# Prompt attention: row sums from the exponential's accumulator, probabilities scaled in place, values loaded per pair of heads

## The chip, the cores and the metric

The kernel runs on one core of a Trainium2 chip. A core has TensorE (PE; its weight loads are listed as PEld), VectorE (DVE), ScalarE (ACT), GpSimd (POOL) and SyncE (SP), which issues most of the transfers. The metric is the device time of one execution in microseconds (us); less is better.

## What is computed

One inference step of a one-layer decoder, all in fp32: 1024 prompt tokens and 64 sampled ones (8 sequences of 8). The change touches the prompt's sparse attention. Of the reference:

```python
def sparse_attend(q, kg, vg, sel_pos, q_pos, rel_bias):
    logits = jnp.einsum('bthd,btkhd->bthk', q.astype(jnp.float32), kg.astype(jnp.float32)) * (HEAD_DIM ** -0.5)
    dist = q_pos[None, :, None] - sel_pos
    bias = rel_bias[rel_bucket(dist)].astype(jnp.float32)
    logits = logits + jnp.transpose(bias, (0, 1, 3, 2))
    logits = jnp.where((dist >= 0)[:, :, None, :], logits, NEG)
    p = jax.nn.softmax(logits, axis=-1)
    return jnp.einsum('bthk,btkhd->bthd', p.astype(vg.dtype), vg)
```

For each query, `sel_pos` are the 256 keys of highest index score. The kernel doesn't gather them for the prompt: it computes the logits of all keys up to the query and adds a mask of about -1e30 at those not chosen. There are 8 heads of 64.

## The kernel before

It is one program with a hand-written instruction stream per engine, tied by semaphores; no scheduler moves anything. The order of the code in each engine's block is the order in which it works. Stages: projections and index scores, a top-k over them, gated mixing, then the prompt's attention (the stretch from 870 to 1186 us), in which the sampled tokens' key logits are computed along the way; after it the sampled tokens' softmax and values together with the output projection, then the feed-forward.

In the prompt's attention all engines walk through 64 blocks m = (h, i): 8 heads h, and in each 8 blocks i of 128 queries against (i + 1) x 128 keys. Per block:

- TensorE computes the logits of block m + 1 (L1603, and L1609 adds the bias near the diagonal), waits for the exponentials of block m, turns them in pieces of 128x128 (L1639, up to four to a PSUM bank), and after every even block multiplies the turned probabilities of the odd block before it, and of the one before that, by the values: `head_values` (L1622). After block (h, 0) it does so for the last block of head h - 1, eight products.
- VectorE forms a product of gathered keys with a sampled query (L1273, 128x1024), adds mask to logits and takes the row's maximum (L1283; the logits come out negated), and reduces its product (L1287). One such product and reduction per block, for the 64 sampled rows.
- ScalarE takes the exponential with that maximum as bias (L988) and brings the turned probabilities of the block before to SBUF (`evacuate_probs`, L464).
- GpSimd gathers the key rows for the products, two transfers per sampled row (L801, four rows ahead); SyncE loads the sampled query to all partitions (L610) and each head's values (`load_head`, L599).

The softmax's division is done last. `vone` holds for each of two heads the values in columns 0 to 63 and ones in columns 64 to 127, so a value product writes the head's result to partitions 0 to 63 of PSUM banks 6 and 7 and the row sums, 64 times over, to partitions 64 to 127. VectorE's `normalise(h - 1)` (L1258, L1259), called after the second block of head h, takes the reciprocal of 64x1024 sums and multiplies. Banks 6 and 7 serve one head at a time: the value products of head h wait for `s_po` >= h, the end of that product.

Of the kernel before, what the change touches and what calls it, by code (L numbers as in the profile page):

```python
# [67 lines left out]
def program(nc, io):  # L68
    ctx = ExitStack()
    with ctx:  # L70
# [5 lines left out]
        def sem(name):  # L76
            return ctx.enter_context(nc.semaphore(name))
# [10 lines left out]
        def view(name, cols, off=0):  # L88
            return arena[:, at[name] + off:at[name] + off + cols]
# [83 lines left out]
        int_b = view("lists", TOPK, 9 * TOPK)  # L173
        idx4 = view("small", 8).bitcast(I32).rearrange("p (s c) -> p s c", s=4)
        sel_new = view("small", ST, 8)
# [22 lines left out]
        pT = view("iqT", NT * SEQ).rearrange("p (k q) -> p k q", k=NT)  # L198
        rl = view("iqT", SEQ, NT * SEQ)
        vone = arena[:, at["z"]:at["z"] + 2 * NT * P].rearrange("p (s k n) -> p s k n", s=2, k=NT)  # L200
        bn = view("wd", 2 * P * H).rearrange("p (h u) -> p h u", h=H)
# [129 lines left out]
        s_qr = [sem(f"query_row_loaded{i}") for i in range(4)]  # L331
        s_ic = sem("value_rows_numbered")
        s_rs = sem("root_step")
# [5 lines left out]
        s_nbT = sem("own_bias_turned")  # L339
        s_E = sem("prompt_exp_done")  # L340
        s_T = sem("prompt_probs_turned")
        s_Te = sem("prompt_probs_evacuated")
# [151 lines left out]
        def _(sp):  # L494
# [100 lines left out]

            def load_head(h):
                if h >= 2:
                    sp.wait_ge(s_pv, (h - 1) * (NT // 2))
                sp.dma_start(vone[:, h % 2, :, 0:HD],  # L599
                             io["v_p"][0, 0, :, h, :].rearrange("(k p) d -> p k d", p=P)).then_inc(s_vo[h % 2], 16)  # L600

            for s in range(3):
                sp.wait_ge(s_zs[s], 16 * sum(1 for k in zstores if n_of(*k) % 3 == s))
            load_head(0)
            load_head(1)
            for h in range(H):
                for r in range(h * 8, h * 8 + 8):
                    if r >= 4:
                        sp.wait_ge(s_kd, r - 3)
                    sp.dma_start(qrow[:, r % 4, :], q_dram[r:r + 1, :].partition_broadcast(P)).then_inc(s_qr[r % 4], 16)  # L610
                    if r % 8 == 3 and 0 < h < H - 1:
                        load_head(h + 1)

# [81 lines left out]
        def _(pool):  # L695
# [95 lines left out]
            for s in range(3):  # L791
                pool.wait_ge(s_zs[s], 16 * sum(1 for k in zstores if n_of(*k) % 3 == s))
            for s in range(2):
                link(nc.gpsimd.memset(vone[:, s, :, HD:P], 1.0))
            nc.gpsimd.memset(ones, 1.0).then_inc(s_built, 1)
# [70 lines left out]
        def _(act):  # L866
# [114 lines left out]


            m = g = 0
            for h in range(H):
                for i in range(NT):
                    act.wait_ge(s_L, m + 1)
                    l = rb[:, m % 2, 0:(i + 1) * P]
                    nc.scalar.activation(l, l, ACT.Exp, scale=-1.0, bias=neg_max[:, m % 2:m % 2 + 1]).then_inc(s_E, 1)  # L988
                    m += 1
                    if i:  # L990
                        g = evacuate_probs(act, h, i - 1, g)
                g = evacuate_probs(act, h, NT - 1, g)


# [99 lines left out]
        def _(dve):  # L1094
            step = [0]

            def link(ins):
                step[0] += 1
                ins.then_inc(s_dve, 1)
                dve.wait_ge(s_dve, step[0])  # L1100
# [152 lines left out]

            def normalise(h):

                dve.wait_ge(s_pv, (h + 1) * (NT // 2))
                up, dn = ps[HD:P, 6:8, :].rearrange("p a n -> p (a n)"), ps[0:HD, 6:8, :].rearrange("p a n -> p (a n)")
                link(nc.vector.reciprocal(rl[0:HD, :], up))  # L1258
                nc.vector.tensor_tensor(mixT[(h % 2) * HD:(h % 2 + 1) * HD, PAIRS + h // 2, 0:SEQ], dn, rl[0:HD, :], ALU.mult).then_inc(s_po, 1)  # L1259
                dve.wait_ge(s_po, h + 1)  # L1260

            dve.wait_ge(s_topk, NT - 2)
            m = 0
            for h in range(H):
                for i in range(NT):
# [11 lines left out]
                    if m >= 2:  # L1277
# [10 lines left out]
                                            AX_X, ALU.add).then_inc(s_kd, 1)  # L1288
                    if h and i == 1:
                        normalise(h - 1)  # L1290
            normalise(H - 1)

# [143 lines left out]
        def _(pe):  # L1436
# [176 lines left out]
            def head_values(h, i):  # L1613

                if i == 1:
                    pe.wait_ge(s_vo[h % 2], 16 * (h // 2 + 1))
                    if h:
                        pe.wait_ge(s_po, h)
                pe.wait_ge(s_Te, turned_after(h * NT + i))
                for k in range(i + 1):  # L1620
                    a, e = max(i - 1, k) * P, (i + 1) * P
                    ins = nc.tensor.matmul(ps[:, 6 + a // 512, a % 512:a % 512 + e - a], vone[:, h % 2, k, :], pT[:, k, a:e],  # L1622
                                           start=(k == 0), stop=(k == i), skip_group_check=True)
                ins.then_inc(s_pv, 1)
# [5 lines left out]
            for m in range(H * NT):  # L1630
                h, i = divmod(m, NT)
                if m + 1 < H * NT:
                    logits(m + 1)
                pe.wait_ge(s_E, m + 1)
                for blocks in probs_groups(i):
# [167 lines left out]
```

## Time and profile before

| | us |
|---|---|
| median of 3 runs | 2275.02 |
| lowest, highest | 2273.69, 2275.46 |
| the profiled execution: its own time | 2272.99 |
| the profiled execution: its span | 2271.2 |

The busy time of the span by engine: PE 1855.6, DVE 1291.8, ACT 546.4, POOL 438.4 us. These are means over stages with different limits, so the rows further down are from the one stage that the change touches. The page cuts the span into 40 slices of 56.8 us; in the six slices of this stage (the 16th to the 21st) the granted TensorE clock, in tenths, reads 7, 8, 7, 8, 7, 8. "Granted clock" 1.00 is 2.4 GHz and 0.50 is 1.2 GHz.

### The profile page before, as it was taken

What the parts mean: (1) busy time and instruction counts of PE and PEld (TensorE: products, weight loads), DVE (VectorE), ACT (ScalarE), POOL (GpSimd) and SP (SyncE); (2) the same over time, 40 slices, a digit from 0 to 9 for tenths busy, and PEclk for the clock granted to TensorE, in tenths of its full rate; (3) what the DMA queues carried; (4) which work ended last, traced back from release to release, by engine and by line L of the source; (5) the groups of instructions that cost most, each with busy time, mean ns of one, the idle gap of its engine ahead of it and who ended that gap; (6) DMA issues with size and microseconds to landing.
All of it is one profiled execution on the core that took longest, in us unless ns stands there. A gap on an engine that the chain in (4) does not pass through costs nothing.

```text
span 2271.2 us, 23503 instructions
## 1 busy us (share of the span) xinstructions
PE 1855.6 (82%) x7856; PEld 1296.9 (57%) x7856; DVE 1291.8 (57%) x1803; ACT 546.4 (24%) x908; POOL 438.4 (19%) x556
## 2 busy tenths in 40 slices
PE   5998999999820008787867887899999999899997
PEld 5544444444310006564542323899999999887865
DVE  2047999999999976888872013333332333344444
ACT  2144222210110002232320112332332332233333
POOL 2000000002810005554545770000000000000000
PEclk6899999999965557787878998899999999999999
DMA  3201123131000026555549771111111111334433
GB/s 126 59 0 51 37 50 97 57 89 17 3 0 0 0 60 194 165 168 161 170 131 299 229 226 52 38 46 46 37 47 46 44 49 37 143 130 124 157 115 112
DMA packets 154702, 205.07 MB, mean 90 GB/s; under 512 B 57331, under 2 KB 105820, under 8 KB 154496
## 3 DMA queue, kind: packets, MB, share of 16 engines
q1 hardware_dynamic: 131376, 131.10, 19.0%
q0 software_dynamic: 22240, 72.12, 10.7%
q10 hardware_dynamic: 1024, 1.05, 0.1%
q8 instruction: 35, 0.57, 0.1%
q14 instruction: 27, 0.22, 0.0%
HBM read 187.26 MB, written 16.80 MB: 90 GB/s over the span
## 4 chain that ended last, share of the span: by engine, by line
PE 55%; DVE 30%; POOL 5%; issue 4%; ACT 2%; DMA 2%; DVEq 2%; SPq 1%; ACTq 0%; POOLq 0%
PE ps L1725 23%; PE ps L1756 12%; DVE arena L1167 7%; DVE arena L1164 6%; POOL arena L801 4%; PE ps L1460 4%; PE ps L1603 4%; DVE arena L1185 3%; DVE arena L1188 3%; DVE arena L1183 3%; PE ps L1622 3%; DVE arena L1258 2%; PE ps L1639 2%; PE ps L1495 2%; PE ps L1609 2%
## 5 line engine op out<-in xcount | busy, mean ns | idle before, releaser
L1725 PE MATMUL ps<-hT_part,ffn_weight_parts 128*128 128x364 f32 (+1 forms) x3168 | 529.9, 330 | 4.7 <-DVE ffn_weight_parts L1373 4.7
L1725 PEld LDWEIGHTS ps<-hT_part,ffn_weight_parts 128*128 128x128 f32 x3168 | 529.6, 189 | 4.9 <-issue 4.9
L1460 PE MATMUL ps<-arena 128*128 128x512 f32 (+3 forms) x1008 | 411.3, 570 | 6.8 <-ACT arena L891 3.6
L1460 PEld LDWEIGHTS ps<-arena 128*128 128x128 f32 (+1 forms) x1008 | 188.5, 205 | 218.1 <-issue 217.9
L1756 PE MATMUL ps<-w_down_parts,gated_parts 128*128 128x512 f32 (+1 forms) x1188 | 277.0, 396 | 15.0 <-DVE arena L1426 9.1
L1756 PEld LDWEIGHTS ps<-w_down_parts,gated_parts 128*128 128x128 f32 (+1 forms) x1188 | 220.3, 186 | 71.4 <-issue 16.0
L801 POOL DMA_INDIRECT arena<-in_cache_k,arena x128 | 164.2, 1283 | 356.8 <-DVE arena L1235 211.3
L1412 DVE TENSOR_TENSOR w_down_parts<-arena,w_down_parts 128x1024 fp32r<-128x1024 f32 x66 | 80.9, 1225 | 160.6 <-ACT gated_parts L1079 160.6
L1579 PE MATMUL ps<-arena 64*128 64x64 f32 x4 | 0.7, 325 | 204.0 <-DVE arena L1233 204.0
L1167 DVE MATCH_REPLACE8 arena<-arena 128x384 f32<-128x384 f32 (+2 forms) x192 | 165.7, 876 | 0.0
L1164 DVE MAX8 arena<-arena 128x8 f32<-128x384 f32 (+2 forms) x192 | 155.5, 879 | 9.9 <-issue 9.8
L1387 DVE TENSOR_SCALAR arena<-arena 128x1024 f32 (+3 forms) x44 | 22.9, 562 | 233.8 <-ACT arena L1054 233.8
L801 POOL DMA_INDIRECT arena<-in_cache_v,arena x128 | 124.5, 972 | 75.5 <-issue 39.3
L1672 PE MATMUL ps<-arena 128*128 128x512 f32 (+1 forms) x288 | 130.9, 609 | 0.0
L1579 PEld LDWEIGHTS ps<-arena 64*128 64x128 f32 x4 | 0.5, 210 | 204.2 <-DVE arena L1233 204.2
L988 ACT ACTIVATE arena<-arena 128x128 f32<-128x128 f32 (+3 forms) x64 | 49.6, 775 | 280.0 <-DVE arena L1283 280.0
L1077 ACT ACTIVATE w_down_parts<-arena 128x1024 fp32r<-128x1024 f32 x66 | 69.9, 1060 | 172.6 <-PE ps L1756 172.6
L1331 DVE TENSOR_TENSOR arena<-ps,arena 128x1024 f32<-128x1024 f32 (+1 forms) x9 | 11.0, 1224 | 171.4 <-PE ps L1672 171.4
L846 POOL COPY arena<-arena 128x2 f32 (+1 forms) x22 | 5.1, 234 | 497.1 <-DVEq L1392 497.1
L1603 PE MATMUL ps<-arena 64*128 64x512 f32 (+2 forms) x192 | 99.1, 633 | 1.4 <-DVE arena L1248 1.4
L1672 PEld LDWEIGHTS ps<-arena 128*128 128x128 f32 (+1 forms) x288 | 52.4, 187 | 79.8 <-issue 78.0
L1639 PE MATMUL ps<-arena 128*128 128x128 f32 x288 | 53.0, 321 | 48.7 <-ACT arena L988 48.4
(236 smaller groups left out, 2206.6 us busy)
## 6 DMA issues: line engine op xcount, KB each, us to landing
arena<-in_w_down SPq DMA_DIRECT2D x66, 512.0 KB, 3.6
arena<-sampled_queries SPq DMA_DIRECT2D x64, 256.0 KB, 3.6
arena<-in_w_in SPq DMA_DIRECT2D x6, 2048.0 KB, 8.0
arena<-in_w_gate SPq DMA_DIRECT2D x22, 512.0 KB, 3.8
arena<-in_w_up SPq DMA_DIRECT2D x22, 512.0 KB, 3.8
arena<-in_cache_idx_k SPq DMA_DIRECT2D x256, 32.0 KB, 1.7
arena<-in_x_prompt SPq DMA_DIRECT2D x8, 512.0 KB, 4.7
arena<-in_w_o SPq DMA_DIRECT2D x2, 2048.0 KB, 14.8
```

The lines of the kernel that those rows point to most:

```text
L801: pool.indirect_dma_start(out=dst[:, c * W:(c + 1) * W], out_offset=None, in_=cache[0].rearrange("n p h d -> (n p) (h d)"), in_offset=bass ...
L1077: nc.scalar.activation(d_parts[:, s, 0, :], d_raw[:, raw_slot, :], ACT.Copy)
L1164: nc.vector.max(eight, sc)
L1167: nc.vector.match_replace(sc, eight, sc, TAKEN)
L1183: nc.vector.max(m8, sc)
L1412: nc.vector.tensor_tensor(d_parts[:, s, 1, :], d_raw[:, raw_slot, :], d_parts[:, s, 0, :].bitcast(F32), ALU.subtract)
L1460: ins = nc.tensor.matmul(ps[0:r, bank_of(n), 0:width], xT[:, k, t * P:t * P + r], w[:, k, :], start=(k == 0), stop=(k == KD - 1))
L1603: nc.tensor.matmul(o[:, 0:e - a], qT[lo:lo + HD, h // 2, i * P:(i + 1) * P], kT[lo:lo + HD, h // 2, a:e], start=True, stop=True)
L1639: ins = nc.tensor.transpose(ps[:, 4 + g % 2, (k % 4) * P:(k % 4 + 1) * P], rb[:, m % 2, k * P:(k + 1) * P], ident)
L1672: ins = nc.tensor.matmul(ps[0:r, bank + half, :], mixT[:, k, t * P:t * P + r], wo[:, k, half * 512:(half + 1) * 512], start=(k == 0), stop ...
L1725: ins = nc.tensor.matmul(ps[:, 3 * w + g, 0:e - a], w_parts[w][:, i, k * P:(k + 1) * P], hT[j][k][:, a:e], start=(k + n == 0), stop=(k + n ...
L1756: ins = nc.tensor.matmul(ps[0:r, 2 * j + half, :], a_parts[:, s, x, j * P:j * P + r], d_parts[:, s, y, half * 512:(half + 1) * 512], start ...
```

## The change

- The exponential (now L993) also writes the row's sum of exponentials, into one of two columns `sums`.
- VectorE, after its reduction, waits for that, takes the reciprocal of the 128x1 sums (L1292) and scales the block's exponentials in place by it (L1293). TensorE turns a block after that (`s_N`) and no longer right after the exponential (`s_E`).
- The ones beside the values go, and `normalise` with them. A value product has 64 columns of weights instead of 128, and writes to partitions 0 to 63 for even heads and 64 to 127 for odd ones, so banks 6 and 7 hold two heads. ScalarE's `place_heads` (L984) copies a finished head to its place, after block (h, 1)'s exponential and the evacuation behind it.
- Values are loaded for two heads at once (`load_pair`), in four loads.

```diff
-            def load_head(h):
-                if h >= 2:
-                    sp.wait_ge(s_pv, (h - 1) * (NT // 2))
-                sp.dma_start(vone[:, h % 2, :, 0:HD],
-                             io["v_p"][0, 0, :, h, :].rearrange("(k p) d -> p k d", p=P)).then_inc(s_vo[h % 2], 16)
+            def load_pair(c):
+                if c >= 2:
+                    sp.wait_ge(s_pv, (c - 1) * NT)
+                sp.dma_start(v_pair[:, c % 2, :, :],
+                             io["v_p"][0, 0, :, 2 * c:2 * c + 2, :].rearrange("(k p) h d -> p k (h d)", p=P)).then_inc(s_vo[c % 2], 16)
...
-                    if r % 8 == 3 and 0 < h < H - 1:
-                        load_head(h + 1)
+                    if r % 8 == 3 and h in (2, 4):
+                        load_pair(h // 2 + 1)
...
-            for s in range(2):
-                link(nc.gpsimd.memset(vone[:, s, :, HD:P], 1.0))
...
+            def place_heads(h):
+
+                act.wait_ge(s_pv, (h + 1) * (NT // 2))
+                r = slice((h % 2) * HD, (h % 2 + 1) * HD)
+                nc.scalar.activation(mixT[r, PAIRS + h // 2, 0:SEQ], ps[r, 6:8, :].rearrange("p a n -> p (a n)"), ACT.Copy).then_inc(s_po, 1)
...
+                    if m >= 2:
+                        act.wait_ge(s_N, m - 1)
                     l = rb[:, m % 2, 0:(i + 1) * P]
-                    nc.scalar.activation(l, l, ACT.Exp, scale=-1.0, bias=neg_max[:, m % 2:m % 2 + 1]).then_inc(s_E, 1)
+                    nc.scalar.activation(l, l, ACT.Exp, scale=-1.0, bias=neg_max[:, m % 2:m % 2 + 1],
+                                         accum_out=sums[:, m % 2:m % 2 + 1]).then_inc(s_E, 1)
...
+                    if h and i == 1:
+                        place_heads(h - 1)
                 g = evacuate_probs(act, h, NT - 1, g)
+            place_heads(H - 1)
...
-                    if h and i == 1:
-                        normalise(h - 1)
-            normalise(H - 1)
+                    dve.wait_ge(s_E, m)
+                    k = (m - 1) % 2
+                    link(nc.vector.reciprocal(inv[:, k:k + 1], sums[:, k:k + 1]))
+                    nc.vector.tensor_scalar(l, l, inv[:, k:k + 1], None, ALU.mult).then_inc(s_N, 1)
...
-                    pe.wait_ge(s_vo[h % 2], 16 * (h // 2 + 1))
-                    if h:
-                        pe.wait_ge(s_po, h)
+                    pe.wait_ge(s_vo[c % 2], 16 * (c // 2 + 1))
+                    if h >= 2:
+                        pe.wait_ge(s_po, h - 1)
...
-                    ins = nc.tensor.matmul(ps[:, 6 + a // 512, a % 512:a % 512 + e - a], vone[:, h % 2, k, :], pT[:, k, a:e],
+                    ins = nc.tensor.matmul(ps[r, 6 + a // 512, a % 512:a % 512 + e - a], v_pair[:, c % 2, k, r], pT[:, k, a:e],
...
-                pe.wait_ge(s_E, m + 1)
+                pe.wait_ge(s_N, m + 1)
```

VectorE in the second block of the second head, before. ISA is the addition of the mask with the maximum, and the read of its result; in brackets are the semaphores that a row waits for.

```order
L1273 SCALAR_TENSOR_TENSOR arena<-arena 128x1024 [waits key_dots_done,query_row_loaded1,rows_gathered1]
L1283 ISA arena<-ps,arena 128x256 [waits prompt_probs_turned,prompt_logits_done]
L1283 ISA arena 128x1
L1287 TENSOR_REDUCE arena<-arena 128x2x8 [waits key_products_done]
L1258 RECIPROCAL arena<-ps 64x1024 [waits prompt_heads_done]
L1259 TENSOR_TENSOR arena<-ps,arena 64x1024 [waits dve_step]
L1273 SCALAR_TENSOR_TENSOR arena<-arena 128x1024 [waits query_row_loaded2,key_dots_done,rows_gathered2,prompt_heads_normalised]
```

The same place of VectorE after the change:

```order
L1274 SCALAR_TENSOR_TENSOR arena<-arena 128x1024 [waits key_dots_done,query_row_loaded1,rows_gathered1]
L1284 ISA arena<-ps,arena 128x256 [waits prompt_probs_turned,prompt_logits_done]
L1284 ISA arena 128x1
L1288 TENSOR_REDUCE arena<-arena 128x2x8 [waits key_products_done]
L1292 RECIPROCAL arena<-arena 128x1 [waits prompt_exp_done]
L1293 TENSOR_SCALAR arena<-arena 128x256 [waits dve_step]
L1274 SCALAR_TENSOR_TENSOR arena<-arena 128x1024 [waits key_dots_done,query_row_loaded2,rows_gathered2]
```

The wait for eight value products (`prompt_heads_done`) has left VectorE; a wait for the block's own exponential has come in every block.

ScalarE from the end of the first head on, after the change; L993 is the exponential, L463 brings turned probabilities to SBUF, L984 is `place_heads`.

```order
L463 ACTIVATE arena<-ps 128x4x128 [waits prompt_probs_turned] x2
L993 ACTIVATE arena<-arena 128x128 [waits prompt_probs_normed,prompt_logits_masked]
L993 ACTIVATE arena<-arena 128x256 [waits prompt_probs_normed,prompt_logits_masked]
L463 ACTIVATE arena<-ps 128x128 [waits prompt_probs_turned,prompt_heads_done]
L984 ACTIVATE arena<-ps 64x1024 [waits prompt_heads_done]
L993 ACTIVATE arena<-arena 128x384 [waits prompt_probs_normed,prompt_logits_masked]
```

`prompt_heads_done`, here for all of the first head's value products, now stands on ScalarE ahead of the third block's exponential; before, L988 of 128x384 followed L464 directly.

## Rows read from the trace of the kernel before

**Rows 1.** Busy time by stretch: PE, PEld, DVE, ACT, POOL; clock, DMA share, GB/s.
```profile
872.00:1186.00 314.00, 257.31 (x950) 170.74 (x949) 257.46 (x272) 86.56 (x161) 162.50 (x128) 0.79 0.54 163
```

**Rows 2.** Chain of waits, one head: start, length in us, what.
```profile
904.62 6.57 DVE arena L1258
...
911.21 1.23 DVE arena L1259
...
914.86 0.90 PE ps L1639 x3
...
940.21 3.26 PE ps L1622 x16
...
943.49 6.57 DVE arena L1258
```

**Rows 3.** Busy time by stretch, the same columns, within that head.
```profile
908.00:913.00 5.00, 0.00 (x0) 0.00 (x0) 4.93 (x3) 0.00 (x0) 0.00 (x0) 0.71 0.54 182
...
923.00:928.00 5.00, 5.00 (x16) 3.55 (x15) 3.33 (x5) 1.48 (x3) 2.87 (x3) 0.59 0.63 200
```

**Rows 4.** Waits, 820 to 1500 us: total, times, longest in us.
```profile
DVE arena L1283 <- PE ps L1609: 33.7, 25, 2.8
```

**Rows 5.** Chain of waits, the stage's end.
```profile
1178.44 6.57 DVE arena L1258
...
1186.29 1.24 DVE arena L1295
```

**Rows 6.** VectorE in order of time: start, length in us, instruction.
```profile
876.92 1.23 DVE L1273 SCALAR_TENSOR_TENSOR arena<-arena 128x1024 f32<-128x1024 f32 x1
...
879.89 1.23 DVE L1273 SCALAR_TENSOR_TENSOR arena<-arena 128x1024 f32<-128x1024 f32 x1
...
894.32 1.23 DVE L1273 SCALAR_TENSOR_TENSOR arena<-arena 128x1024 f32<-128x1024 f32 x1
...
896.61 1.22 DVE L1287 TENSOR_REDUCE arena<-arena 128x16 f32<-128x1024 f32 x1
897.95 1.23 DVE L1273 SCALAR_TENSOR_TENSOR arena<-arena 128x1024 f32<-128x1024 f32 x1
```

**Rows 7.** Groups by line and shape: count, busy us, mean ns, idle before.
```profile
L1186 DVE COPY arena<-arena 128x8 f32 x32 | 5.5, 172 | 0.0
L1283 DVE DVE_READ_ACCUMULATOR2_ANT arena<- 128x1 f32 x64 | 5.3, 83 | 0.0
L1147 DVE TENSOR_SCALAR arena<-arena 128x1024 f32<-128x1024 f32 x1 | 0.8, 753 | 0.5 <-ACT arena L930 0.5
L1147 DVE TENSOR_SCALAR arena<-arena 128x384 f32<-128x384 f32 x1 | 0.4, 421 | 32.4 <-ACT arena L930 32.4
...
L988 ACT ACTIVATE arena<-arena 128x1024 f32<-128x1024 f32 x8 | 9.2, 1149 | 14.7 <-DVE arena L1283 14.7
L1007 ACT ACTIVATION_READ_ACCUMULATOR arena<-arena 128x1 f32 x8 | 1.5, 185 | 0.0
```

**Rows 8.** The value loads' issue, and their median us to landing.
```profile
842.66 3.70 SPq L599 DMA_DIRECT2D arena<-out_v_p  x2
arena<-out_v_p SPq DMA_DIRECT2D x2, 256.0 KB, 11.7
```

**Rows 9.** GpSimd in order of time, and a scaling beside later gathers.
```profile
933.29 1.91 POOL L801 DMA_INDIRECT arena<-in_cache_k,arena  x1 [2.24 <-DVE arena L1287]
935.50 0.95 POOL L801 DMA_INDIRECT arena<-in_cache_k,arena  x1 [0.30 <-issue]
L1337 DVE TENSOR_SCALAR arena<-arena 128x1024 f32<-128x1024 f32 x8 | 6.1, 762 | 2.1 <-DMA residual<-arena 2.1
```

**Rows 10.** Busy time by stretch where TensorE multiplies with 64 columns; the instruction's group.
```profile
1396.00:1402.00 6.00, 6.00 (x12) 1.93 (x12) 0.53 (x1) 0.00 (x0) 0.00 (x0) 0.53 0.02 4
1402.00:1408.00 6.00, 6.00 (x16) 1.91 (x15) 0.00 (x0) 0.00 (x0) 0.00 (x0) 1.00 0.00 0
L1672 PE MATMUL ps<-arena 128*64 128x512 f32 x32 | 16.6, 684 | 0.0
```

More of the change, by code:

```diff
@@ L173, in program @@
         int_b = view("lists", TOPK, 9 * TOPK)
-        idx4 = view("small", 8).bitcast(I32).rearrange("p (s c) -> p s c", s=4)
         sel_new = view("small", ST, 8)
@@ L198, in program @@
         pT = view("iqT", NT * SEQ).rearrange("p (k q) -> p k q", k=NT)
-        rl = view("iqT", SEQ, NT * SEQ)
-        vone = arena[:, at["z"]:at["z"] + 2 * NT * P].rearrange("p (s k n) -> p s k n", s=2, k=NT)
+        v_pair = arena[:, at["z"]:at["z"] + 2 * NT * P].rearrange("p (s k n) -> p s k n", s=2, k=NT)
+        sums, inv = view("small", 2), view("small", 2, 2)
         bn = view("wd", 2 * P * H).rearrange("p (h u) -> p h u", h=H)
@@ L331, in program @@
         s_qr = [sem(f"query_row_loaded{i}") for i in range(4)]
-        s_ic = sem("value_rows_numbered")
         s_rs = sem("root_step")
@@ L340, in program @@
         s_E = sem("prompt_exp_done")
+        s_N = sem("prompt_probs_normed")
         s_T = sem("prompt_probs_turned")
@@ L593, in _ @@
                              .partition_broadcast(BUCKETS)).then_inc(s_db, 16)
-            def load_head(h):
-                if h >= 2:
-                    sp.wait_ge(s_pv, (h - 1) * (NT // 2))
-                sp.dma_start(vone[:, h % 2, :, 0:HD],
-                             io["v_p"][0, 0, :, h, :].rearrange("(k p) d -> p k d", p=P)).then_inc(s_vo[h % 2], 16)
+            def load_pair(c):
[3 more added lines that the diff above has]
+                             io["v_p"][0, 0, :, 2 * c:2 * c + 2, :].rearrange("(k p) h d -> p k (h d)", p=P)).then_inc(s_vo[c % 2], 16)
             for s in range(3):
                 sp.wait_ge(s_zs[s], 16 * sum(1 for k in zstores if n_of(*k) % 3 == s))
-            load_head(0)
-            load_head(1)
+            load_pair(0)
+            load_pair(1)
             for h in range(H):
@@ L1252, in _ @@
             sampled_bias()
[L1254 to L1260, printed above, removed]
             dve.wait_ge(s_topk, NT - 2)
@@ L1613, in head_values @@
             def head_values(h, i):
+                c, r = h // 2, slice((h % 2) * HD, (h % 2 + 1) * HD)
                 if i == 1:
-                    pe.wait_ge(s_vo[h % 2], 16 * (h // 2 + 1))
-                    if h:
-                        pe.wait_ge(s_po, h)
+                    pe.wait_ge(s_vo[c % 2], 16 * (c // 2 + 1))
+                    if h >= 2:
+                        pe.wait_ge(s_po, h - 1)
                 pe.wait_ge(s_Te, turned_after(h * NT + i))
```

## Prediction, made before the changed kernel ran

> **What bounds the kernel now.** I read the page's busy times and slices, then the busy times of each engine in the prompt-attention stretch, then the chain of waits there, and last the single instructions of one head. From 872 to 1186 us TensorE and VectorE are each busy for 257 of 314 us, at a mean granted clock of 0.79 [rows 1]: neither sets the pace alone. The chain shows why. Per head it is TensorE's work, then `normalise`: a reciprocal of 6.57 us and a product of 1.23 us on VectorE, and TensorE's next piece follows only at 914.86, 10.2 us after the last value product [rows 2]. In that time VectorE does nothing for the next logits, so TensorE has no probabilities to turn, and L1622 of the next head would have to wait for the same result anyway.
>
> A second cost hides behind this. TensorE stood idle, and its clock fell: 0.71 on average from 908 to 913 means full speed for 2.1 us and half speed after 910.1; 0.59 from 923 to 928 means that full speed came back at 927.1 [rows 3]. TensorE worked from 914.86 to 927.1, 12.3 us, at 1.2 GHz, and then at 2.4 GHz. VectorE waits for logits in this part; all its waits for L1609 are 33.7 us, 4.2 a head [rows 4].
>
> A head takes (1178.44 - 904.62) / 7 = 39.1 us [rows 2, 5]. The stage is the first ten blocks up to the first `normalise`, seven heads, and the last `normalise`, 1178.44 to 1186.29, 7.85 us [rows 5].
>
> **What goes.** Eight reciprocals and eight products, 7.8 us each time, on the chain. Two memsets on GpSimd that fill the ones beside the values: nothing, that engine waits there. The value products keep their number and their columns and only write 64 rows instead of 128: I take their time as unchanged.
>
> **What VectorE gets.** Per block of 128 queries a reciprocal of 128x1 and a scaling of 128 x n in place. A scaling by a column took 753 ns at 1024 columns and 421 at 384 [rows 7]; on the line through these (0.52 ns a column, 288 ns at 128) the eight widths of a head add up to 4.16 us. A 128x1 reciprocal from SBUF is not in the trace: not less than the accumulator's read, 83 ns, not more than a 128x8 copy, 172 ns [rows 7]. I take 172, the nearer kind, and 30 ns at each of two joints: 8 x 0.23 = 1.8 us a head.
>
> VectorE must now also wait for the exponential. In the last block the reduction began at 896.61 and takes 1.22 us [rows 6]; the exponential starts about 0.1 us after it and takes 1.15, and reading its accumulator adds 0.19 [rows 7]. So it is late by about 0.25 us at 1024 columns, by 0.15 at 896, and hidden below: 0.3 us a head. What is queued behind this wait is VectorE's next key product; TensorE waits for the scaled block.
>
> Undisturbed, a block took VectorE 2.97 us at 384 columns and 3.63 at 1024 [rows 6]; on that line eight blocks take 25.4. VectorE's new head is 25.4 + 4.2 + 1.8 + 0.3 = 31.7 us. That is a floor.
>
> **What TensorE needs.** It is busy 257.3 / 8 = 32.2 us a head [rows 1]. The 12.3 us at half clock are worth 6.15 at full clock, so a head is 26.1 us of work at 2.4 GHz. At full clock throughout VectorE is the bound, 31.7. If the clock stays low for the same part of the work (6.15 of 26.1, 24%), that part costs 12.3 instead of VectorE's 7.5, and a head is 31.7 - 7.5 + 12.3 = 36.5. The long idle goes, which speaks for the first; TensorE will wait a little in every light block, which speaks for the second. I take the middle, 34.1.
>
> **The other edits.** ScalarE takes over the evacuation (64x1024, about 1.15 us by the 1024-column exponential, [rows 7]); it is off the chain as long as ScalarE is ready for the next exponential (see rivals). Since odd and even heads go to different halves of the partitions, L1622's wait is for the head before last: nothing. The loads by pairs are four of 512 KB instead of eight of 256 KB; the first, issued at 843 us, took 11.7 us to land [rows 8], and its first use comes in the third block, after 876.92 [rows 6]: even doubled it is covered. Later pairs have more than a head's time. SyncE waits for `s_pv` only twice, with query rows behind it that are four blocks ahead: nothing.
>
> **The sum.** First part: nine blocks that are each 0.79 us longer (6.3 / 8): +7.1, less about 1 that VectorE waits for logits there now: +6. Seven heads: 7 x (34.1 - 39.1) = -35. Last piece: 1.15 for 7.85: -6.7. The softmax's first three additions on VectorE no longer wait for the last head: about -1. Together -37. On the execution of the profile (2273.0 us, span 2271.2) that gives 2236; on the median, 2275.0, it gives 2238. What follows, from the second group of sampled values on, hangs on the same event and moves as a block.
>
> **Rivals.**
> A. The clock stays up and VectorE sets the pace: 31.7 a head, or 30.5 with a reciprocal of 83 ns and joints that cost nothing. Sum: 7 x -7.4 to -8.6, +6 or +5, -6.7, -1: 2214 to 2221. For it: no idle of 10 us is left. Against: thin stretches.
> B. The new wait on ScalarE. `place_heads` stands ahead of the third block's exponential and waits for the eight value products, 3.26 us at full clock [rows 2], so 6.5 at half, then 1.15. VectorE reaches that block about 5 us after the first block is scaled: hidden at full clock, some 3 us late at half. With that in each head: 37 a head, 2275 - 15 + 6 - 7.7 = 2258.
> C. GpSimd becomes the bound. A gather that begins with VectorE's product of two SBUF operands took 1.91 us, the other one 0.95 [rows 9]: 3.5 us a row with two gaps of 0.3. If the scaling holds it up just as long as it runs, a row is 3.5 + 0.5 = 4.0 to 4.2, 32 to 34 a head: a floor just under my forecast, and with the cold clock on top some 36, 2251. The Trainium skill (SBUF — State Buffer, Who interferes with whom) says that a scaling of this kind uses a port pair that GpSimd shares, and that whichever comes second waits. The trace agrees for the two-operand product (1.91 against 0.95). For VectorE as the one held up it hardly does: 762 ns beside gathers, 753 without [rows 7, 9].
> D. Slower: TensorE's clock doesn't come up at all. Every block now has a wait for VectorE, and value products use half the columns. At 1.2 GHz throughout a head is 26.1 x 2 = 52 us: 7 x 13, and about 15 in the first part: 2370. It decides below a mean clock of 26.1 / 39.1 = 0.67 in the stretch. Against: products with 64 columns alone brought the clock from 0.53 to 1.00 at 1402 us [rows 10], so narrow columns are no hindrance.
> E. It doesn't do what it says: the chain turns from `normalise` to the eight scalings with their waits and a head stays at about 39: 2270 to 2279. VectorE would have to lose 7 us a head beyond the 31.7, and no row shows that.
>
> **How the numbers follow.** Forecast (33 to 35.5 a head) 0.52; A 0.15; B or C 0.17; E 0.05; D 0.11. The range leaves out D and E, and reaches from A's low end to just past B: 2214 to 2262. A measurement of this kernel can tell about 0.2%, 4.5 us, from no change. Faster: forecast, A, B and C, 0.84; same 0.05; slower 0.11.
>
> **What would show it.** Right: no VectorE instruction over 2 us in the stretch; a head of 33 to 35.5 us; scalings of 0.29 to 0.75 us; VectorE busier than TensorE there; mean clock above 0.75. Wrong: TensorE busy through the stretch at a clock under 0.67 (D); VectorE's logits waiting for ScalarE's evacuation in each head's third block (B); VectorE's key product waiting for gathers, which it hardly does now (C); or a reciprocal of 128x1 far over 0.17 us.

## The result

| | before | after |
|---|---|---|
| median, us (4 runs each, one chip) | 2275.24 | 2208.96 |
| lowest, highest of after | | 2203.61, 2211.73 |
| the profiled execution: its own time | 2272.99 | 2211.73 |
| the profiled execution: its span | 2271.2 | 2210.0 |

After takes 0.9707 of the time of before (95% interval 0.9685 to 0.973): 66 us less by the medians, 61 by the two profiled executions. The forecast was 2238, with a range from 2214 to 2262. The sign was right, and the gain was some 1.8 times the 37 us forecast, 5 us outside the range.

Busy time by stretch of the prompt's attention after the change, which answers to [rows 1] and has its columns: PE, PEld, DVE, ACT, POOL; granted clock, DMA share, GB/s.

```profile
882.00:897.00 15.00, 15.00 (x38) 8.38 (x37) 11.37 (x19) 4.27 (x10) 7.18 (x7) 0.51 0.62 179
...
897.00:1125.00 228.00, 209.20 (x881) 117.69 (x880) 210.17 (x350) 92.79 (x213) 120.10 (x113) 0.99 0.64 196
```

From 897 us on TensorE has full speed nearly all the time (0.99; before, 0.79 over the stage), and both engines are busy for 92% of it. The first head is still slow: half speed until about 897 us.

The chain of waits over the heads (start, length, what), which answers to [rows 2] and [rows 5]. L1625 is the value product, L984 `place_heads`, L1307 the softmax's fourth addition, which was L1305 in before.

```profile
909.92 3.38 PE ps L1625 x16
...
940.11 3.38 PE ps L1625 x16
...
971.81 3.38 PE ps L1625 x16
...
1122.94 3.47 PE ps L1625 x16
...
1126.43 1.02 ACT arena L984
...
1128.94 1.08 DVE arena L1307
```

A head is 940.11 - 909.92 = 30.2 us where it was 39.1. Two of the seven are 31.7, as 971.81 - 940.11, and the last is 28.9, so the mean is (1122.94 - 909.92) / 7 = 30.4. By pieces: the first head's last value products end at 913.30, and in before `normalise` began at 904.62: +8.7. Seven heads: 7 x (30.4 - 39.1) = -60.8. From the last head's value products to that addition it is 1128.94 - 1126.41 = 2.5 us; in before the same row of the chain reads

```profile
1189.23 1.08 DVE arena L1305
```

and 1189.23 - 1178.44 is 10.8: -8.3. Together -60.4 of the 61.2 by which the spans differ; the other 0.8 us lie elsewhere.

VectorE in order of time in after: the wait in a head's third block, and one whole block of 640 columns. L1274 is the key product, L1284 mask and maximum, L1288 the reduction, L1292 the reciprocal of 128x1, L1293 the scaling.

```profile
914.81 0.56 DVE L1284 CUSTOM_DVE_ANT_0 arena<-ps,arena 128x384 f32<-128x384 f32 x1 [1.07 <-PE ps L1611]
...
920.41 1.22 DVE L1274 SCALAR_TENSOR_TENSOR arena<-arena 128x1024 f32<-128x1024 f32 x1
...
922.29 1.21 DVE L1288 TENSOR_REDUCE arena<-arena 128x16 f32<-128x1024 f32 x1
923.42 0.15 DVE L1292 RECIPROCAL arena<-arena 128x1 f32<-128x1 f32 x1
923.61 0.55 DVE L1293 TENSOR_SCALAR arena<-arena 128x640 f32<-128x640 f32 x1
924.08 1.22 DVE L1274 SCALAR_TENSOR_TENSOR arena<-arena 128x1024 f32<-128x1024 f32 x1
```

VectorE has one wait for TensorE in this head, 1.07 us for the third block's logits, which follow the eight last value products of the head before on TensorE. Without it a head is 30.2 - 1.1 = 29.1 us of VectorE's work, with 0.17 us in it that the last block waits for its exponential. The reciprocal starts 1.13 us after the reduction does, before that has ended, and the next key product starts before the scaling has ended.

The waits of the whole stage (total, times, longest), which answer to [rows 4], and the new groups:

```profile
PE ps L1642 <- DVE arena L1293: 17.7, 41, 1.0
DVE arena L1284 <- PE ps L1611: 16.3, 13, 2.6
ACT arena L984 <- PE ps L1625: 14.3, 8, 3.5
```
```profile
L798 POOL DMA_INDIRECT arena<-in_cache_k,arena x120 | 128.2, 1069 | 118.7 <-DVE arena L1288 98.2 <-issue 20.5
...
L1292 DVE RECIPROCAL arena<-arena 128x1 f32<-128x1 f32 x64 | 10.0, 156 | 2.0 <-ACT arena L993 1.4
...
L1293 DVE TENSOR_SCALAR arena<-arena 128x1024 f32<-128x1024 f32 x8 | 6.0, 754 | 0.3
...
L1293 DVE TENSOR_SCALAR arena<-arena 128x128 f32<-128x128 f32 x8 | 2.3, 287 | 0.3
```

TensorE waits for VectorE 41 times, never over 1.0 us. VectorE's waits for logits fell from 33.7 to 16.3 us. ScalarE waits in `place_heads`, and nothing waits for ScalarE there.

### The profile page after: what moved, and what is told of

It reads as the page before. It is cut to its first block, busy times and chain, and to the rows that moved or that the text cites. A ratio compares the mean times of both kernels' runs of the same rounds, so it can differ in the third digit from the quotient of the medians.

```text
span 2210.0 us, 23735 instructions
## 1 busy us (share of the span) xinstructions
PE 1832.0 (83%) x7856; PEld 1255.7 (57%) x7856; DVE 1263.0 (57%) x1915; ACT 560.5 (25%) x980; POOL 411.1 (19%) x554
## 4 chain that ended last, share of the span: by engine, by line
PE 50%; DVE 34%; POOL 5%; issue 5%; ACT 2%; DMA 2%; DVEq 2%; SPq 1%; ACTq 0%; POOLq 0%
PE ps L1728 24%; PE ps L1759 13%; DVE arena L1176 8%; DVE arena L1173 6%; POOL arena L798 4%; PE ps L1462 4%; DVE arena L1194 3%; DVE arena L1197 3%; DVE arena L1192 3%; DVE arena L1274 2%; PE ps L1625 2%; DVE arena L1288 2%; PE ps L1497 2%; DVE arena L1284 2%; PE ps L1675 1%
## 5 line engine op out<-in xcount | busy, mean ns | idle before, releaser
L798 POOL DMA_INDIRECT arena<-in_cache_k,arena x128 | 137.5, 1075 | 335.1 <-DVE arena L1244 214.3
L993 ACT ACTIVATE arena<-arena 128x128 f32<-128x128 f32 (+3 forms) x64 | 49.6, 775 | 203.1 <-DVE arena L1284 203.1
L1401 DVE TENSOR_TENSOR arena<-arena,ps 128x364 f32 (+2 forms) x66 | 33.2, 530 | 99.8 <-PE ps L1728 73.0
L888 ACT ACTIVATE arena<-ps 128x512 f32<-128x512 f32 (+1 forms) x36 | 21.5, 596 | 264.5 <-PE ps L1462 264.5
```

The source lines that it names most:

```text
L798: pool.indirect_dma_start(out=dst[:, c * W:(c + 1) * W], out_offset=None, in_=cache[0].rearrange("n p h d -> (n p) (h d)"), in_offset=bass ...
```

## The experiments

Two theories had to be told apart. The first: in before a long reciprocal on VectorE stopped TensorE, and the granted clock behind the stop cost more time on top; with the stop gone VectorE sets the pace, at 29 us a head. The rival: the clock is no part of it, or TensorE sets the pace. All ratios are to the kernel before, run beside each on the same chip, with 95% intervals; a head is given as most of a kernel's seven show it.

| kernel | a head, us | median, us | ratio |
|---|---|---|---|
| before | 39.1 (mean; 38.7 to 39.9) | 2274 to 2278 | 1 |
| after, again | 30.2 | 2213.55 | 0.9717 [0.9701, 0.9734] |
| no_reciprocal | 27.6 | 2191.69 | 0.9603 [0.9571, 0.9635] |
| long_idle | 40.9 | 2284.32 | 1.0018 [1.0001, 1.0036] |
| short_idles | 36.9 to 37.8 | 2262.48 | 0.9921 [0.9891, 0.9951] |
| no_scaling | 27.3 | 2191.87 | 0.9629 [0.961, 0.9647] |
| joint_back | 31.0 | 2217.34 | 0.9741 [0.9722, 0.976] |
| diag_dve | 31.7 | 2222.64 | 0.9765 [0.9748, 0.9783] |
| diag_act | 31.7 | 2219.07 | 0.9761 [0.9738, 0.9785] |
| act_tail | 31.0 | 2224.36 | 0.9761 [0.9732, 0.979] |
| head_loads | 30.2 | 2212.09 | 0.9715 [0.9696, 0.9735] |
| inverse_spread | 29.6 | 2205.08 | 0.9701 [0.9687, 0.9714] |
| inverse_later | 28.8 | 2199.20 | 0.9663 [0.9646, 0.968] |

### The stop and the clock

The kernel before without its long reciprocal (no_reciprocal):

```diff
-                link(nc.vector.reciprocal(rl[0:HD, :], up))
-                nc.vector.tensor_tensor(mixT[...], dn, rl[0:HD, :], ALU.mult).then_inc(s_po, 1)
+                nc.vector.tensor_scalar(mixT[...], dn, 0.125, None, ALU.mult).then_inc(s_po, 1)
```

> The kernel before, with the reciprocal of 64x1024 left out: `normalise` multiplies the head's sums by a constant, so the division is left out. It keeps the chain (eight value products, then VectorE, then TensorE's next piece), shorter by 6.57 us a head. Theory (the long stop of TensorE is what lowers its clock): a stop of 10.2 - 6.6 = 3.6 us is short enough, the clock stays up, VectorE's 25.4 + 1.3 = 26.7 or TensorE's 26.1 with some waits set the pace, a head is 28 to 30 instead of 39.1: 7 x -9 to -11, and 6.6 in the last piece: 2190 to 2205. Rival (the clock falls all the same): only the chain's own 8 x 6.6 = 53 goes: 2218 to 2226.

This kernel leaves the division out; only its time is of use. Measured: 2191.69 us, as the theory had it, with heads of 27.6, so more than the chain's own 53 us went: 83 from before's 2275, 87 from the 2278 of before beside it. The first line is from the chain of waits, as is the second; the third is busy time by stretch, over one head.

```profile
910.67 3.26 PE ps L1621 x16
...
938.28 3.26 PE ps L1621 x16
```
```profile
938.00:965.60 27.60, 26.66 (x120) 17.55 (x120) 25.48 (x34) 10.74 (x20) 20.44 (x17) 1.00 0.80 239
```

The clock is 1.00 for the whole head, with the ones still beside the values, so the narrower value products of the changed kernel are not needed to bring it up. The expectation misjudged the stop, though. TensorE in order of time in before shows it:

```profile
904.51 0.91 PE L1603 MATMUL ps<-arena 64*128 64x384 f32 x2
...
907.25 0.70 PE L1609 MATMUL ps<-arena 128*128 128x256 f32 x2
914.86 0.90 PE L1639 MATMUL ps<-arena 128*128 128x128 f32 x3 [6.92 <-ACT arena L988]
```

While `normalise` ran from 904.62 on, TensorE had logits left for two blocks and worked until 907.95. It stood idle for 6.9 us, not 10.2; and without the reciprocal it has no stop over 0.8 us, where 3.6 was expected. What a stop of 3.6 us does to the clock was therefore not tried.

The changed kernel with a needless reciprocal on VectorE after the second block of a head (long_idle), and with the same time in pieces after every block (short_idles):

```diff
+                    if h and i == 1:          # long_idle
+                        link(nc.vector.reciprocal(filler[0:HD, :], view("score", SEQ, ...)[0:HD, :]))
...
+                    if h and m < H * NT:      # short_idles
+                        link(nc.vector.reciprocal(filler[0:HD, 0:P], view("score", P, ...)[0:HD, :]))
```

> The changed kernel with a reciprocal of 64x1024 that nobody needs put on VectorE after the second block of each head but the first, where `normalise` was; it waits for nothing. VectorE's head becomes 29.0 + 6.6 = 35.6 us. Theory (a stop of several us lowers TensorE's clock, and the time at half clock costs more than the stop): a head is 37 to 40 instead of 30.4, 2255 to 2276, with VectorE waiting for logits after each stop as before. Rival (the clock is no part of it): VectorE's time alone, 35.6 to 36 a head, 2245 to 2249.

> The same time of VectorE in eight pieces: a needless reciprocal of 64x128, about 0.82 us, after every block's scaling but those of the first head. VectorE's head is again 29.0 + 6.6 = 35.6. Theory (the length of the stop matters): TensorE's stops are one or two us each, the clock stays above 0.9 and a head is 35.6 to 36: 2245 to 2249, and below the kernel with the one long reciprocal by 8 to 25. Rival: as long as that one, within 4 us; or the clock falls in the many short stops, above it.

Measured: 2284.32 and 2262.48 us. Both lie above what the theory gave, the first by 8 us. VectorE in order of time in long_idle, one row of TensorE, then the busy time by stretch:

```profile
912.75 6.54 DVE L1296 RECIPROCAL arena<-arena 64x1024 f32<-64x1024 f32 x1
...
928.73 0.82 DVE L1285 CUSTOM_DVE_ANT_0 arena<-ps,arena 128x640 f32<-128x640 f32 x1 [1.44 <-PE ps L1614]
...
933.59 0.96 DVE L1285 CUSTOM_DVE_ANT_0 arena<-ps,arena 128x768 f32<-128x768 f32 x1 [1.10 <-PE ps L1614]
...
940.04 1.09 DVE L1285 CUSTOM_DVE_ANT_0 arena<-ps,arena 128x896 f32<-128x896 f32 x1 [2.44 <-PE ps L1614]
...
953.61 6.54 DVE L1296 RECIPROCAL arena<-arena 64x1024 f32<-64x1024 f32 x1
```
```profile
922.74 0.90 PE L1645 MATMUL ps<-arena 128*128 128x128 f32 x3 [5.83 <-DVE arena L1294]
```
```profile
920.00:926.00 6.00, 3.26 (x8) 1.75 (x9) 5.93 (x12) 2.17 (x6) 2.20 (x3) 0.53 0.39 94
926.00:932.00 6.00, 6.00 (x16) 3.50 (x14) 4.52 (x8) 1.40 (x3) 2.96 (x3) 0.50 0.58 172
```

A head is 953.61 - 912.75 = 40.9 us. VectorE's own work is 29.1 + 6.6 = 35.7; the rest is its waits for logits, 1.44 + 1.10 + 2.44 = 5.0, and they lie behind a stop of 5.8 us, from whose end on TensorE is busy without a pause to past 940 us. It runs at half speed there until about 937 us (0.50 up to 936, 0.65 from 936 to 938, then 1.00); the longest wait, up to 940.04, comes just behind that. No run has such a stop without the fall, so that the 5 us are the clock's is read from these rows and not shown by a run of its own. This is the picture of before, made again in the changed kernel, and nearly its time (0.2% above). So here VectorE's reciprocal cost a head its own length and 5 us more.

The pieces in short_idles take 0.94 us each and not 0.82. VectorE at the ends of one of its heads and its one wait between them, then the busy time by stretch within that head:

```profile
982.85 0.75 DVE L1294 TENSOR_SCALAR arena<-arena 128x1024 f32<-128x1024 f32 x1
...
1012.66 1.09 DVE L1285 CUSTOM_DVE_ANT_0 arena<-ps,arena 128x896 f32<-128x896 f32 x1 [0.82 <-PE ps L1614]
...
1020.61 0.76 DVE L1294 TENSOR_SCALAR arena<-arena 128x1024 f32<-128x1024 f32 x1
```
```profile
996.00:1002.00 6.00, 6.00 (x19) 3.65 (x17) 5.90 (x9) 1.19 (x3) 4.21 (x4) 0.53 0.57 191
1002.00:1008.00 6.00, 6.00 (x14) 3.29 (x14) 5.93 (x11) 1.55 (x4) 4.14 (x3) 0.50 0.55 178
```

The head is 1020.61 - 982.85 = 37.8 us: VectorE's own 29.1 + 8 x 0.97 = 36.9 (0.97 from the start of a piece to that of the key product behind it), and a wait of 0.8. Two of the heads after the first have no such wait and are 36.9. VectorE does 1.2 us a head more here than in long_idle, and a head is 3.1 to 4.0 us shorter. But the theory is only half right: the clock falls here too (0.53, 0.50), behind stops of TensorE of no more than 1.5 us, and the run is 13 us above what was expected, half of it the size of the pieces (55 x 0.12 = 7). The fall costs 0.8 us a head and not 5.0, because VectorE is busy for 5.9 of 6 us under it and has its logits nearly in time. So by these two runs what a fall costs depends on whether the other engine needs TensorE's work just then.

### Who sets the pace

The changed kernel without reciprocal and scaling (no_scaling), and with VectorE's wait put back (joint_back):

```diff
-                    dve.wait_ge(s_E, m)       # no_scaling
-                    k = (m - 1) % 2
-                    link(nc.vector.reciprocal(inv[:, k:k + 1], sums[:, k:k + 1]))
-                    nc.vector.tensor_scalar(l, l, inv[:, k:k + 1], None, ALU.mult).then_inc(s_N, 1)
...
-                pe.wait_ge(s_N, m + 1)
+                pe.wait_ge(s_E, m + 1)
```
```diff
+                    dve.wait_ge(s_kd, r + 1)  # joint_back
                     dve.wait_ge(s_E, m)
```

> The changed kernel without reciprocal and scaling: TensorE turns the exponentials as they are, so the prompt's attention is left without its division. Theory (VectorE sets the pace): VectorE falls to 25.4 us a head, below TensorE's 26.1 at full clock, and with waits of 1.4 as now a head is 27 to 28 instead of 30.4: 7 x -2.4 to -3.4, and about 4 less in the first part: 2181 to 2188. Rival (TensorE and its clock set the pace already): within 5 us of 2209. A third: with less slack TensorE waits more and the clock falls: above 2209.

> The changed kernel, with one wait added: VectorE's reciprocal waits for the end of the reduction ahead of it, as the key product did before. Theory (VectorE sets the pace, and the scaling was cheaper than predicted because the small reciprocal starts while the reduction drains, 1.13 us after its start instead of 1.35): +0.22 us in every block that doesn't wait for its exponential anyway, 6 of 8, and part of that lost in waits for logits: +6 to +12 us on 2209, so 2215 to 2221, and the gap from the reduction's start to the reciprocal's reads 1.3 to 1.4. Rival (the block is cheap for another reason, or VectorE is not what sets the pace): within 3 us of 2209.

Without the scaling, and so without the division: 2191.87, 17 to 22 us below the two medians of after, with most heads 27.3. One head, busy time by stretch:

```profile
940.00:967.30 27.30, 26.08 (x116) 15.43 (x117) 23.77 (x33) 12.28 (x28) 20.25 (x16) 1.00 0.79 245
```

With VectorE's work gone the pace falls until TensorE is the bound: busy 26.1 of 27.3 us at a clock of 1.00. So VectorE did set the pace in after, with 2.9 us a head to gain. That is less than the 3.7 us by which VectorE's work shrank, hence 2192 and not 2181 to 2188. The edit also lets TensorE turn a block right after its exponential, so by itself it doesn't tell VectorE's work from the longer way to the turning; joint_back and short_idles, which only add to VectorE, lengthen a head by nearly what they add, and do.

With the wait back: 2217.34, heads of 31.0. VectorE's block of 640 columns in joint_back, to be held against the same block of after above:

```profile
956.11 1.21 DVE L1274 SCALAR_TENSOR_TENSOR arena<-arena 128x1024 f32<-128x1024 f32 x1
...
957.99 1.21 DVE L1288 TENSOR_REDUCE arena<-arena 128x16 f32<-128x1024 f32 x1
959.23 0.16 DVE L1293 RECIPROCAL arena<-arena 128x1 f32<-128x1 f32 x1
...
959.91 1.21 DVE L1274 SCALAR_TENSOR_TENSOR arena<-arena 128x1024 f32<-128x1024 f32 x1
```

The reciprocal starts 1.24 us after the reduction instead of 1.13, and the block takes 3.80 instead of 3.67: 0.13 us, six tenths of the 0.22 expected, and the gap stays under the 1.3 to 1.4 expected. Eight such blocks, less 0.1 us of waiting, come to about the 0.8 us by which a head grew. The time is 4 to 8 us above after's two medians; the intervals overlap with both, so it is the rows that show this cost rather than the time.

### Other ways to divide

In diag_dve TensorE's transpose becomes a product with the identity scaled by the reciprocals, so that VectorE scales 128 columns in every block; in diag_act ScalarE builds that matrix; in act_tail ScalarE scales the exponentials of the last four blocks of a head.

```diff
-                        ins = nc.tensor.transpose(ps[...], rb[:, m % 2, k * P:(k + 1) * P], ident)
+                        ins = nc.tensor.matmul(ps[...], rb[:, m % 2, k * P:(k + 1) * P], row_scale[:, m % 2, :], start=True, stop=True)
...
-                    nc.vector.tensor_scalar(l, l, inv[:, k:k + 1], None, ALU.mult).then_inc(s_N, 1)
+                    nc.vector.tensor_scalar(row_scale[:, k, :], ident, inv[:, k:k + 1], None, ALU.mult).then_inc(s_N, 1)
```

> The changed kernel, but the division rides on the turning: VectorE multiplies the 128x128 identity by the reciprocals (one instruction of 128 columns in every block, instead of the scaling of 128 to 1024), and TensorE multiplies the block by that in place of the transpose. Theory: VectorE's head is 25.4 + 8 x 0.11 = 26.3 us, TensorE's work is the same in number and columns, a head is 27.5 to 28.5, 2185 to 2193. Rival: a product costs TensorE more than a transpose of the same size; with 36 of them a head at 0.1 us more, 29.7 + waits, 2205 or more.

> As the kernel with the scaled identity, but ScalarE scales the identity, right after its exponential, once VectorE has the reciprocal. Theory (VectorE sets the pace): VectorE loses only the reciprocal, which takes the joint's place, 25.4 us a head; TensorE gets the block 0.3 to 0.5 us later through ScalarE; a head 27 to 28.5, 2181 to 2193. Rival: the longer way exponential, reciprocal, scaled identity ends last in the light blocks and TensorE waits for it in each: 8 x 0.5 more, 2200 to 2215.

> The changed kernel, but in the last four blocks of every head (640 to 1024 columns are 128 x 5 to 8) ScalarE scales the exponentials, once VectorE has the reciprocal. VectorE loses 0.55, 0.62, 0.69 and 0.75 us a head: 29.0 - 2.6 = 26.4, about TensorE's 26.1. Theory (VectorE sets the pace, ScalarE has room): a head 27.5 to 28.5, 2188 to 2196. Rival (ScalarE is slower at it, 1.15 against 0.75 us at 1024 columns, and TensorE waits for it in the wide blocks): 2203 or more.

All three have medians above after's two: 2222.64, 2219.07, 2224.36. For act_tail the intervals just touch (0.9732 against 0.9734), and its rows say more: its heads are 31.0, and two of the seven, with a fall of the clock each, 34.2 and 32.6. In diag_dve and act_tail the rival held; diag_act missed both, since its cause was that of diag_dve (TensorE is busy 31.1 of 31.7 us there too). In diag_dve, the group of the turning, and one head by stretch:

```profile
L1643 PE MATMUL ps<-arena 128*128 128x128 f32 x565 | 79.0, 287 | 2.8 <-DVE arena L1294 2.3
```
```profile
945.00:976.70 31.70, 31.29 (x156) 20.31 (x155) 27.05 (x48) 12.71 (x29) 15.40 (x17) 1.00 0.70 215
```

The 288 transposes have become 565 records of the same size (576 in diag_act, and some can be missing from a trace). A product in fp32 takes two where a transpose takes one; 36 more a head at some 0.11 us (16 records of it take 1.80 us in the chain) are 4 us, and TensorE is the bound at 31.3 of 31.7 us. In act_tail VectorE's work fell as meant (26.5 of 31.0 us), but TensorE now waits for ScalarE; TensorE's waits and VectorE's:

```profile
DVE arena L1287 <- PE ps L1618: 28.9, 21, 2.7
...
PE ps L1652 <- ACT arena L465: 8.5, 9, 1.0
PE ps L1652 <- ACT arena L997: 8.2, 7, 1.2
```

L997 is the scaling, L465 the evacuation queued behind it. TensorE's lost 2 us a head come back as VectorE's waits for logits, 28.9 us in all (13.0 in after over the same stretch).

### The loads by pairs

```diff
-                sp.dma_start(v_pair[:, c % 2, :, :], ...)
+                for j in range(2):
+                    sp.dma_start(v_pair[:, c % 2, :, j * HD:(j + 1) * HD], ...)
```

> The changed kernel with one part undone: each pair's values come in two loads of 256 KB, one per head. Theory (the loads are covered by at least a block): within 3 us of the changed kernel in the same call. Rival (bytes per packet matter, 256 instead of 512, beside the gathers): 4 us slower or more.

> The changed kernel once more, beside the two that follow: 2203 to 2212 by the runs so far, heads of 30.2 us, with one or two of 31.7 where the granted clock fell once.

2212.09 beside 2213.55: no difference, as predicted. The changed kernel itself came at 2213.55, just over the 2203 to 2212 expected of it.

### A version that beats both

no_reciprocal says that the chain of before was not the fault, only the price of its reciprocal. So the old order with a cheap division (inverse_spread), and then `normalise` moved behind the next key product (inverse_later):

```diff
+                nc.vector.reciprocal(inv[:, h % 2, :], sums[:, h % 2, :]).then_inc(s_R, 1)
...
+                for i in range(NT):
+                    ins = nc.tensor.matmul(ps[HD:P, 6 + i // 4, ...], inv[:, h % 2, i:i + 1].to_broadcast([P, HD]), ident, start=True, stop=True)
...
+                nc.scalar.activation(rl[0:HD, :], ps[HD:P, 6:8, :].rearrange("p a n -> p (a n)"), ACT.Copy).then_inc(s_rl, 1)
...
-                link(nc.vector.reciprocal(rl[0:HD, :], up))
```
```diff
+                    if h and i == 2:          # inverse_later, ahead of the mask
+                        normalise(h - 1)
...
-                    if h and i == 1:
-                        normalise(h - 1)
```

> The kernel before with its chain kept, but the division made cheap: the exponential's accumulator gives the row sums, VectorE takes one reciprocal of 128x8 per head, TensorE spreads it over 64 partitions by eight products with the identity (16 passes of 128 columns), ScalarE copies that to SBUF under the last value products, and `normalise` is one product of 64x1024 as before. Theory (what the reciprocal of 6.57 us cost was VectorE's time and the clock behind a long stop; a stop of some 3.6 us costs no clock): VectorE 25.4 + 1.2 + 0.2 = 26.8, TensorE 26.1 + 16 x 0.115 = 27.9, a head 28.5 to 29.5, that is 0.9 to 1.9 above the kernel without the reciprocal: 2199 to 2207, below the changed kernel by 2 to 10. Rival (the spreading and its copy lengthen the stop, and the clock falls again): heads of 33 or more, 2225 and up.

> The kernel with the spread inverses, with VectorE's `normalise` moved by one instruction: after the key product of the third block and no longer ahead of it. VectorE waits 2.8 us a head there for the value products (the product of 64x1024 at 937.53), and the next logits are ready about 0.2 us after that product ends. Theory (VectorE's wait can be filled: the key product of 1.23 us needs nothing of TensorE): the addition of the mask in the third block begins 0.9 to 1.0 us earlier, 29.57 - 0.95 = 28.6 a head, 7 x -0.95 = 6 to 7 us less than 2205: 2196 to 2201. Rival (TensorE sets the pace of that head, and the logits come no earlier): within 2 us of 2205.

Measured: 2205.08 and 2199.20, both within the times of their theories. The product of `normalise` on VectorE, first in inverse_spread, then twice in inverse_later:

```profile
937.53 1.22 DVE L1276 TENSOR_TENSOR arena<-ps,arena 64x1024 f32<-64x1024 f32 x1 [2.79 <-PE ps L1642]
```
```profile
943.56 1.22 DVE L1276 TENSOR_TENSOR arena<-ps,arena 64x1024 f32<-64x1024 f32 x1 [1.44 <-PE ps L1642]
...
972.31 1.22 DVE L1276 TENSOR_TENSOR arena<-ps,arena 64x1024 f32<-64x1024 f32 x1 [1.44 <-PE ps L1642]
```

The wait of 2.79 us shrank to 1.44, and a head to 972.31 - 943.56 = 28.8 us. Whether inverse_spread beats after can't be told by the times, as their intervals overlap (its heads are 29.6 against 30.2); inverse_later does, by 0.4 to 0.7%, with intervals apart.

## Why the prediction was wrong

The mechanism and the sign were right: the reciprocal on the chain went, TensorE's long stop with it, and the clock came up. The size was off, in these steps.

1. **The step that failed: "I take the middle, 34.1."** The head was weighed between 31.7 (full clock, VectorE sets the pace) and 36.5 (half clock for as much of the work as before). The case was the first, rival A's, which had a chance of 0.15: the granted clock is 0.99 from 897 us on. That is 7 x 2.4 = 17 of the 26 us missing in the seven heads. [rows 10] spoke for it, and the waits of a light block, which spoke against it, never exceed 1.0 us. What had been read from the chain [rows 2] as a stop of 10.2 us was one of 6.9 us: the chain shows what ended last, not what TensorE did meanwhile.

2. **The term that was mis-sized: VectorE's "31.7 us. That is a floor."** It measured 29.1, and a head took 30.2. The added work was put at 4.16 + 1.8 + 0.3 = 6.3 us and cost 29.1 - 25.4 = 3.7. The scalings were right to the hundredth (754 and 287 ns at the ends, 4.16 us for the eight), the reciprocal nearly (156 ns for 172). Wrong were the joints: 30 ns each, for which no row was given, were added to the length, as if each instruction began no earlier than where the one before ended. In before the key product came 1.35 us after the reduction's start [rows 6] and now the reciprocal comes after 1.13; joint_back shows 0.11 to 0.13 of that as the wait for the reduction, which the reciprocal doesn't need. The scaling follows 0.04 us behind the reciprocal, but the key product starts 0.08 us ahead of the scaling's end. From 31.7 to the measured head of 30.4 it is 7 x 1.3 = 9 us.

3. **The first part**: +6 predicted, +8.7 measured. Its clock was not foreseen: from 882 to 897 us it is 0.51, and in before, by the same view, it was 0.97. Whether the change or the execution decides that is open (see the last section):

```profile
882.00:897.00 15.00, 15.00 (x66) 9.95 (x66) 13.73 (x19) 6.08 (x11) 11.60 (x9) 0.97 0.78 240
```

4. **The last piece and the softmax**: -7.7 predicted, -8.3 measured. The loads: nothing, as predicted and as head_loads shows. The memsets and SyncE's waits were put at nothing too; no run takes them apart, and 0.8 us is all that the pieces leave over.

5. **The rivals.** A happened, with a head of 30.4, just under its 30.5. Its own terms were added wrongly: 7 x -8.6 + 5 - 6.7 - 1 = -62.9, that is 2212 and not 2214; the profiled pair's -61.2 lies within them, the median at 2209 just under. B did not: `place_heads` waits 1.8 us a head and VectorE's third block waits for TensorE, not for ScalarE. D did not: in the heads behind 897 us the clock fell only for a few us, in two of them. E did not.

6. **Rival C** is the place where its rule holds and its price fell away. GpSimd in order of time in after, the first gather of a row three times, and VectorE's scalings beside the last two:

```profile
923.77 1.21 POOL L798 DMA_INDIRECT arena<-in_cache_k,arena  x1 [1.21 <-DVE arena L1288]
...
946.97 1.07 POOL L798 DMA_INDIRECT arena<-in_cache_k,arena  x1 [2.10 <-DVE arena L1288]
...
957.77 1.33 POOL L798 DMA_INDIRECT arena<-in_cache_k,arena  x1 [1.33 <-DVE arena L1288]
```
```profile
946.80 0.42 DVE L1293 TENSOR_SCALAR arena<-arena 128x384 f32<-128x384 f32 x1
...
957.66 0.62 DVE L1293 TENSOR_SCALAR arena<-arena 128x768 f32<-128x768 f32 x1
```

A gather that begins inside a scaling is longer than 0.95 by 0.12 to 0.38 us, growing with what is left of the scaling (0.25 us after 946.97, 0.51 after 957.77). The Trainium skill (SBUF — State Buffer, Who interferes with whom) has the shared port pair go to the instruction that was issued first, for all of its length; the trace agrees, and the scalings beside gathers keep their 420 and 620 ns. On the other side it differs: a key product that begins while a gather runs keeps its 1.22 us (the one at 924.08, shown in the result, begins inside the gather of 923.77), so VectorE was not held up, and the measurement decides. But the scaling also stands between the gather and the key product, which in before held a gather up for 0.96 us [rows 9]. So the gathers became shorter, 1069 ns on average for 1291 in before's stage, and GpSimd waits for VectorE. In no_scaling, without the scaling, they took 1296 again.

## What to carry to other kernels

Where a slow instruction stops a second engine, look first at whether that instruction must be slow, and at what the second engine can still do meanwhile: here the old order with a cheap division, once its wait was filled, beat the reworked order (2199 against 2209 to 2214). Price instructions that are added to a busy engine by the distance between starts in a like place of the trace, not by length plus a joint, and before a range is drawn at the middle of two cases, price each case and ask which rows speak for it. Work that is moved from one engine to another (the scaled identity to TensorE, the scaling to ScalarE) frees the first one's cycles but puts the other one's queue on the chain.

## What was not expected of the hardware

- The granted clock fell in short_idles behind stops of TensorE of at most 1.5 us, and hardly fell in after, whose stops are up to 1.0. In after two heads of seven show one fall each and are 1.5 us longer (31.7 for 30.2). What decides it was not settled.
- When the clock first comes up in the stage differs between kernels whose first head is the same up to there: the clock of 872 to 897 us was 0.75 in the profiled execution of inverse_spread and 0.50 in that of inverse_later. The times of the changed kernel spread over 2203.6 to 2214.3 us, with mean clocks of 0.907 to 0.900; this is as much as several of the differences looked for, and only the rows of a head tell those apart.
- A transpose of 128x128 in fp32 is one record on TensorE, a product of that size two, of some 0.11 us each (diag_dve, diag_act).
